# Banded attention with sinks: the band's mask added by VectorE instead of by TensorE products

## The diff under test

The two mask products of each group go, with the rounded copies of mask and identity that they read. `sink_max` gets an addition of the mask over the group's two banks, in place, between the copy of the sink and the maximum. In VectorE's order the third scaling stands ahead of the last maximum, and in TensorE's order the first value products stand ahead of the last scores.

```diff
--- before.py
+++ after.py
@@ -293,7 +293,6 @@
 
 
         h2, h3 = (xh[:, :, 0:BAND], xh[:, :, BAND:2 * BAND]), (xl[:, :, 0:OWN], xl[:, :, OWN:2 * OWN])
-        wnr, identr = xl[:, 0, BAND:2 * BAND], xl[:, 1, BAND:BAND + P]
         ktab = cst[:, C_ZERO:C_ZERO + P]
         turns, qgain = cst[:, C_PERM:C_PERM + 6 * ROT].rearrange("p (b w) -> p b w", b=3), at("qgain", 207.125, [64], F32)
         qnorm, rown = at("qnorm", D0 + 9.5, [3 * KC], F32), at("rown", D0 + 9.75, [2, 2], F32)
@@ -1796,9 +1795,7 @@
             square_sum(KC - 1)
 
             ve.wait_ge(sig("win_in"), 16)
-            ve.tensor_copy(identr, ident)
-            link(ve.tensor_copy(wnr, wn[:, :]))
-            ve.tensor_scalar(wnr[:, 0:1], wn[:, 0:1], 0.0, None, ALU.mult).then_inc(*mark("win_ready"))
+            ve.memset(wn[:, 0:1], 0.0).then_inc(*mark("win_ready"))
             ve.wait_ge(*marked("r_own"))
             ve.memset(rown[0:1, 1, :], 0.0).then_inc(*mark("first_row"))
             for n in VECTOR_PIECES:
@@ -1860,7 +1857,9 @@
                 ready(ve, f"sb{g}")
                 b = BANK[f"s{g}"]
                 keys = ps[:, b:b + 2, :].rearrange("p a (c k) -> p a c k", k=BAND)
+                ve.wait_ge(*marked("win_ready"))
                 link(ve.tensor_copy(keys[:, :, :, 0], vec[:, V_SINK + 4 * g:V_SINK + 4 * g + 4].rearrange("p (c a) -> p a c", a=2)))
+                link(ve.tensor_tensor(keys, keys, wn[:, :].unsqueeze(1).unsqueeze(1).broadcast_to((P, 2, 2, BAND)), ALU.add))
                 ve.tensor_reduce(sm[:, g % 2, 0, :], keys.rearrange("p a c k -> p (a c) k"), AX, ALU.max, negate=True)\
                     .then_inc(sig("s_max"), 1)
 
@@ -1917,8 +1916,8 @@
             sink_max(2)
             sink_scale(1)
             band_copy(0)
+            sink_scale(2)
             sink_max(3)
-            sink_scale(2)
             band_copy(1)
             sink_scale(3)
             band_copy(2)
@@ -2491,21 +2490,16 @@
                 if g == 0:
                     pe.wait_ge(*marked("kd_own"))
                     pe.wait_ge(*marked("kd_other"))
-                    pe.wait_ge(*marked("win_ready"))
                 pe.wait_ge(*marked(f"q_in{g // 2}"))
                 use = (f"s{g}", f"sb{g}")
                 open_bank(use[0])
                 open_bank(use[1])
                 for n in range(2):
                     cols = slice(BAND * n, BAND * n + BAND)
-                    for h in range(2):
-                        own = rows_of(h)
-                        pe.matmul(bank(use[h], cols), q2[own, 2 * g + n, :], kd[own, g, :], start=(n == 0), stop=False,
-                                  skip_group_check=True)
-                for h in range(2):
-                    filled(pe.matmul(bank(use[h]).rearrange("p (n t) -> p n t", n=2), identr,
-                                     wnr.unsqueeze(1).broadcast_to((P, 2, BAND)), start=False, stop=True, skip_group_check=True),
-                           use[h])
+                    ins = [pe.matmul(bank(use[h], cols), q2[rows_of(h), 2 * g + n, :], kd[rows_of(h), g, :], start=(n == 0),
+                                     stop=True, skip_group_check=True) for h in range(2)]
+                filled(ins[0], use[0])
+                filled(ins[1], use[1])
 
             def band_turn(g):
                 pe.wait_ge(sig("s_prob"), g + 1)
@@ -2568,8 +2562,8 @@
             band_turn(0)
             own_quad(QUAD_Z + 1, 1)
             own_quad(QUAD_Z + 1, 2)
+            band_values(0)
             band_scores(3)
-            band_values(0)
             own_quad(QUAD_Z + 1, 3)
             band_turn(1)
             band_turn(2)
```

## The computation

```python
rel_ok = (c_idx <= a_idx + BLOCK) & (c_idx > a_idx + BLOCK - WINDOW)
...
s = jnp.einsum("bqkgd,bckd->bkgqc", qb, kb) * scale
mask = rel_ok & ((blk > 0) | (c_idx >= BLOCK))
s = jnp.where(mask[None, None, None], s, NEG_INF)
m = jnp.maximum(jnp.max(s, axis=-1, keepdims=True), sink)
p = jnp.exp(s - m)
denom = jnp.sum(p, axis=-1, keepdims=True) + jnp.exp(sink - m)
o = jnp.einsum("bkgqc,bckd->bqkgd", p / denom, vb)
...
return (o * jax.nn.silu(z)) @ w_out
```

## The kernel as it stood

| | before |
|---|---|
| time, median of 3 runs | 445.44 us (lowest 444.7) |
| the profiled execution's own time | 446.31 us |
| span in the profile (slowest core) | 444.3 us, cores 439.7 to 444.3 |
| TensorE busy (PE) | 433.7 us, 98% |
| VectorE busy (DVE) | 247.7 us, 56% |
| ScalarE busy (ACT) | 266.1 us, 60% |
| GpSimd busy (POOL) | 278.1 us, 63% |

### Its profile

How to read it: one execution, slowest core, us unless ns; L and a number is a source line. 1 busy time by engine, 2 the same in 40 slices (tenths; PEclk the granted TensorE clock), 3 DMA queues, 4 the chain that set the end, 5 groups by cost and what they waited for, 6 DMA issues and landing times.

```text
span 444.3 us, 7364 instructions; the slowest of 8 cores (439.7 to 444.3 us)
## 1 busy us (share of the span) xinstructions
PE 433.7 (98%) x2800; PEld 382.1 (86%) x2800; DVE 247.7 (56%) x446; ACT 266.1 (60%) x465; POOL 278.1 (63%) x164
## 2 busy tenths in 40 slices
PE   8799999999999999999999999999999999999997
PEld 8588887797788898778998999999999999876765
DVE  2689365436456477667737435434444455975572
ACT  3782567755426677789425856444443578778970
POOL 0004024964225828868925759988888778999774
PEclk9899999999999999999999999999999999999999
DMA  7980455044014022212832646565555587698511
GB/s 156 280 279 11 117 169 190 10 137 138 1 47 134 11 96 62 89 49 60 263 113 80 215 159 209 189 180 185 167 183 187 189 248 233 173 277 273 186 45 47
DMA packets 33482, 64.88 MB, mean 146 GB/s; under 512 B 3084, under 2 KB 22188, under 8 KB 33448
## 3 DMA queue, kind: packets, MB, share of 16 engines
q1 hardware_dynamic: 32904, 64.16, 46.7%
q10 hardware_dynamic: 544, 0.26, 0.2%
HBM read 61.79 MB, written 0.52 MB: 140 GB/s over the span
## 4 chain that ended last, share of the span: by engine, by line
PE 84%; POOL 5%; DVE 4%; DMA 2%; ACT 2%; issue 1%; SPq 0%; DVEq 0%; ACTq 0%
PE ps L1960 17%; PE ps L1961 16%; PE ps L1962 16%; PE ps L2334 9%; POOL weights_a L628 3%; PE ps L2193 3%; PE ps L2007 3%; PE ps L2021 3%; DMA xin<-in_x 2%; PE ps L1990 2%; PE ps L2446 2%; PE ps L2527 2%; PE ps L2448 2%; PE ps L2447 2%; POOL weights_c L628 2%; PE ps L2042 1%
## 5 line engine op out<-in xcount | busy, mean ns | idle before, releaser
L525 POOL TENSOR_TENSOR weights_a<-weights_in_a,weights_a 128x1024 fp32r<-128x1024 f32 x50 | 119.3, 2399 | 80.7 <-ACT weights_a L716 80.0
L1961 PE MATMUL ps<-xl,weights_a 128*128 128x258 f32 (+3 forms) x376 | 111.6, 297 | 0.0
L1961 PEld LDWEIGHTS ps<-xl,weights_a 128*128 128x128 f32 x376 | 71.1, 189 | 1.7
L1960 PE MATMUL ps<-xh,weights_a 128*128 128x258 f32 (+3 forms) x216 | 68.3, 316 | 0.2 <-DVE h_split L1376 0.2
L716 ACT ACTIVATE weights_a<-weights_in_a 128x1024 fp32r<-128x1024 f32 x50 | 52.5, 1057 | 24.8 <-DMA weights_in_a<-in_w 24.7
L1962 PE MATMUL ps<-xh,weights_a 128*128 128x258 f32 (+3 forms) x216 | 66.3, 307 | 0.0
L1960 PE MATMUL ps<-xl,weights_a 128*128 128x258 f32 (+1 forms) x176 | 49.8, 283 | 0.0
L1962 PE MATMUL ps<-xl,weights_a 128*128 128x258 f32 (+1 forms) x176 | 49.5, 281 | 0.0
L1319 DVE TENSOR_TENSOR split_a<-ps,split_a 128x512 fp32r<-128x512 f32 (+1 forms) x32 | 20.9, 654 | 47.6 <-ACT split_a L738 47.6
L1960 PEld LDWEIGHTS ps<-xh,weights_a 128*128 128x128 f32 x216 | 40.7, 188 | 6.2 <-issue 4.5
L1962 PEld LDWEIGHTS ps<-xh,weights_a 128*128 128x128 f32 x216 | 40.6, 188 | 2.1
(11 more groups left out here) (354 smaller groups left out, 1125.1 us busy)
## 6 DMA issues: line engine op xcount, KB each, us to landing
weights_in_a<-in_w SPq DMA_DIRECT2D x68, 512.0 KB, 4.1
weights_in_b<-in_w SPq DMA_DIRECT2D x22, 512.0 KB, 4.3
weights_in_c<-in_w SPq DMA_DIRECT2D x8, 512.0 KB, 5.5
xin<-in_x SPq DMA_DIRECT2D x5, 512.0 KB, 12.4
vback<-vtok SPq DMA_DIRECT2D x4, 448.0 KB, 3.5
xin<-in_x SPq DMA_DIRECT2D x3, 384.0 KB, 11.3
weights_in_a<-in_w SPq DMA_DIRECT2D x3, 384.0 KB, 10.8
xs<-in_x SPq DMA_DIRECT2D x1, 1032.0 KB, 8.9
```

The source lines that it names most:

```text
L525: pool.tensor_tensor(wlo[s][:, :, :], wraw[s][:, :, :], whf[s][:, :, :], ALU.subtract).then_inc(sig(f"w_lo{s}"), 1)
L1960: pe.matmul(dst, whi[s][:, k, :], a, start=(n == 0), stop=False)
L1961: pe.matmul(dst, whi[s][:, k, :], z, start=False, stop=False)
```

## A guess before measuring

TensorE was taken as fed almost without a gap from 402 to 428 us. Despite 2.3 us returned, VectorE's 5.1 us of passes and the late second copy gave +1.5 us, plus a few tenths for gates: 446.9 us, range 444.0 to 448.6.

## On the chip

New time over old: 1.0068, so slower.

| | before | with the change |
|---|---|---|
| time, median | 445.44 us (9 runs, lowest 443.78) | 448.59 us (9 runs, lowest 446.89) |
| the profiled execution's own time | 446.31 us | 449.24 us |
| span of the slowest core | 444.3 us | 447.4 us |
| spans of the eight cores | 439.7 to 444.3 us | 441.7 to 447.4 us |
| VectorE busy | 247.7 us | 247.6 us |

The ratio is 1.0068, with a 95% interval of 1.0046 to 1.0091. The kernel is slower by about 3 us, 0.7%.

What follows compares the result with a forecast made beforehand.

Steps and rivals of the forecast that it cites:

- the right mechanism: TensorE's second value products wait for ScalarE's copy of the second turned block, which runs behind the last exponentials: +1.5 us.
- 0.57 us back on TensorE: Removing the two mask products of each of four groups gives back about 0.57 us per group, 2.3 us in all.
- each pass of the addition with its link: VectorE's added pass over 128x1024 in the banks, once per group: 1.27 us each, 5.1 us for four.
- the end of the second scaling: VectorE's added passes pile up from the second on, so the second scaling ends near 414.9 us.
- The copy behind it: VectorE's copy of the first turned block, which the first value products wait for, ends near 415.6 us.
- the first value products end: On TensorE, now ahead of the last scores, they end near 417.3; last scores are there near 418.4 instead of 417.4.
- The copy of the second turned block: ScalarE runs the last exponentials, about 1.8 us, before this copy, moving it from 420.98 to about 423.1 us.
- the second value products: TensorE's value products behind ScalarE's copy of the second turned block move from 422.21 to about 423.75 us, +1.5 us.
- the third scaling, put earlier: On VectorE, the earlier third scaling keeps the third turn free but doesn't help the chain to the second value products.
- a few tenths for the gates: Gates on ScalarE behind the second value products may add a few tenths; all later TensorE work is contiguous and moves along.
- a way to the other side: Last scores early enough that exponentials don't hold up the second copy: TensorE keeps 2.3 us, about 443.2 us; over 2% faster: 0.01.
- the three copies that go: Three small VectorE copies further ahead are removed; they lie off the path.

## Afterwards

### Why the prediction was right on the sign and the range, and where it missed

The forecast was 446.9 us, slightly slower, between 444.0 and 448.6. Measured were 448.59 us against 445.44 us, ratio 1.0068 (1.0046 to 1.0091). The sign was forecast from the right mechanism: the value products held up behind the second copy. The range was kept by 0.01 us, which is luck, as two terms were too small, both to the same side: a cost of 1.5 us was forecast, and about 3 us were measured.

Times below count from each core's first score product of the last attention, and the fourth value products, those of the last group, mark the end of the stage.

The main cause is the order of the work together with the passes that VectorE got, not the passes by themselves. With both moves taken back and VectorE's addition kept, the kernel took 443.42 us against 444.3 us of the kernel before beside it, ratio 0.9993 (0.9968 to 1.0017), and the fourth value products started 28.5 us behind the first scores, against 28.9 before. With the moves alone, the mask products still on TensorE, they started at 30.0. With both in place, they start at 31.4, and at 33.0 on the six cores whose clock falls. So the moves cost 2.9 us beside VectorE's passes and 1.1 us without them. The last scores stand behind the first value products, these behind VectorE's copy, and that copy behind the additions of groups 1 and 2. ScalarE then copies the second turned block only after the last exponentials, though the block had been ready for about 2 us, and TensorE waits 2.1 us.

Point by point:

- The forecast gave each group 0.57 us back on TensorE. From the first scores to the second it is 3.10 us instead of 3.55, from the second to the third 2.64 instead of 3.13: 0.45 to 0.49 us, slightly less.
- It charged 1.27 us for each pass of the addition with its link. The trace has 1.23 us, and 1.27 us from its start to that of the maximum: right. The Trainium skill (VectorE: DVE Perf Modes, The TRN2 errata) gives (N+151)/0.96 ns for an addition of this type, 1224 ns for 1024 elements as an estimate; the measured pass, whose operand and output lie in PSUM, agrees with it.
- It put the end of the second scaling 12.7 us behind the first scores; it was 12.8. The copy behind it was put at 13.4; it ended at 13.7, because VectorE again waits 0.24 us between the scaling and the copy.
- It let the first value products end at 15.1. The last scores started behind them at 15.85. Here the sum was mis-sized: 0.24 us between the copy's end and the products' start were not counted, and the four products took 1.95 us, where about 1.7 us were charged. The copy of the second turned block was forecast at 20.9 and came at 21.7; the second value products were forecast at 21.55 and came at 22.4. The term was forecast at +1.5 us and measured at +2.4.
- It said that the third scaling, put earlier, keeps the third turn free but doesn't help this chain: right, and too mild. With only TensorE's order put back the stage still ended 0.8 us later than before, because the last maximum stands behind that scaling; putting that back too brought it 0.4 us below before.
- It let everything behind the second value products move along unchanged, with a few tenths for the gates. The gates added nothing: from the second value products to the third it is 2.67 us before and with the change, where the clock holds. From the third to the fourth it is 0.1 us more. But on six of eight cores the granted clock fell from 2.4 to 1.2 GHz behind the wait, and cost 1.6 us more. That term was missing. With zeros multiplied in the wait no core showed the drop, and the kernel took 446.76 us, ratio 1.0051 (1.0031 to 1.0072) to before. In seven runs with the zeros 3 of 56 cores had a mean clock below 0.998, with the change 32 of 56.
- It named a way to the other side: if the last scores come early enough, TensorE keeps the 2.3 us of its mask products. That needs the old order, and even there, with the addition alone, the stage ended only 0.4 us earlier than before, since TensorE then waits 0.5 us for VectorE to free a bank, and the second copy still stands behind the last exponentials.
- It put the three copies that go off the path: right. They took 4.6 us of VectorE, and yet the addition alone shortened the cores' spans by no more than the 0.4 us of this stage.

The sizes of the two missed terms, 0.9 and 1.6 us, make 2.5 us on a core that has the drop. With the 0.1 us behind the third value products the stage ended 4.1 us later there, where 1.5 us were forecast. The whole kernel lost 3.0 us, because the slowest core is picked among eight, and which one it is depends also on an earlier drop, at 15 to 20 us, that the kernel before has too: the spans of single cores differ by 4.6 us before and by 5.7 us after.

### What to carry to other kernels

Before work is moved to an engine with slack, look at the order on the engine that receives it and on the one behind it: slack that is spread over four waits is used up where its passes stand one behind another, here for 9.4 us. Look also at a short copy that TensorE needs next and that stands behind a long operation whose input comes late: here ScalarE was idle for 3.6 us, the block to be copied was ready about 0.5 us before that idle time ended, and the copy still came behind 1.8 us of exponentials. Whether the copy put ahead of them would pay was not run. And when a change moves work and changes orders at once, time the two apart: the addition alone gave -0.4 us in the stage and the two moves alone +1.1, and together they gave +2.5 us, before the clock's drop.

### What the runs showed of the hardware

TensorE's clock fell on six of eight cores when it had been idle for 1.5 us at 413.7 us and for 2.1 us at 421.6 us (times of core 7). It fell on none when only one wait was there, of 1.0 us (the moves alone) or 1.5 us (the change with the last scores put back ahead of the first value products, which has another wait, of 0.5 us, about 8 us before), nor with both waits where the second was filled with products of zeros down to 0.2 us. So products of zeros kept the clock up, though they add nothing to the result. Cores 0 and 2 kept 2.4 GHz with the same two waits, and over seven runs of the change 3 to 6 of eight cores had a mean clock below 0.998, against 0 to 2 in the runs of every other kernel here, so the same program may or may not lose it.

The fall came about 1 us behind the end of the second wait on core 7, in the middle of the value products. At 1.2 GHz those took 2.76 us instead of 1.96 and the gate turns behind them 1.91 instead of 1.04.

Two rounding copies of VectorE, of 128x128 and 128x256, took 1.92 and 2.51 us in the kernel before, while a copy of the first form elsewhere in it took 0.23 us. Why is not shown.
